# Squares of two norms added in pairs on VectorE before the mean matmul, in a hybrid decoder block

## The edit

For the MLP input's norm (B) and the final norm (F), VectorE adds the square of each odd tile to that of the even tile before it, in place and in bf16 (steps `paB`, `paF`). TensorE then does one mean matmul for a pair, 4 in place of 8 for each of these norms and chunks. ScalarE squares all 8 tiles as before, into the same two buffers; before it overwrites the even one it waits for the pair's add, and before the odd one for the pair's matmul. The matmuls of the pair stand at the odd tile; that of B is placed 0.6 us later in the list. The other two norms keep a matmul for each square.

```diff
                 if i >= 56:
                     put(end + 0.05, "sqF", s, i - 56)
-                    put(end + 3.3, "ssF", s, i - 56)
+                    if i % 2:
+                        put(end + 3.3 - 1.2, "paF", s, i - 56)
+                        put(end + 3.3, "ssF", s, i - 56)
...
                 put(end + 1.1, "sqB", c, i)
-                put(end + 2.6, "ssB", c, i)
+                if i % 2:
+                    put(end + 2.6 - 0.6, "paB", c, i)
+                    put(end + 2.6 + 0.6, "ssB", c, i)
...
+PAIRS = {"ssB": "paB", "ssF": "paF"}
...
                 def add_square(bank, kind, c, i):
 
                     n = SQ_NO[kind, c, i]
-                    e.wait_ge(a_sq, n + 1)
-                    e.matmul(bank[:], lhsT=mean1024[:], rhs=sq[n % NSQ][:], start=(i == 0), stop=(i == 7)).then_inc(p_ss, 1)
+                    if kind in PAIRS:
+                        e.wait_ge(v_pa, PA_NO[PAIRS[kind], c, i] + 1)
+                    else:
+                        e.wait_ge(a_sq, n + 1)
+                    e.matmul(bank[:], lhsT=mean1024[:], rhs=sq[n % NSQ][:], start=(i == (kind in PAIRS)), stop=(i == 7)).then_inc(p_ss, 1)
...
                 def square(kind, c, i, src):
                     n = SQ_NO[SQUARES[kind], c, i]
                     if n >= NSQ:
-                        e.wait_ge(p_ss, n + 1 - NSQ)
+                        last = SQ_STEP[n - NSQ]
+                        if last[0] in PAIRS and last[2] % 2 == 0:
+                            e.wait_ge(v_pa, PA_NO[PAIRS[last[0]], last[1], last[2] + 1] + 1)
+                        else:
+                            e.wait_ge(p_ss, SS_NO[last] + 1)
                     act(sq[n % NSQ][:], src, AF.Square).then_inc(a_sq, 1)
...
+                    elif kind in PAIRS.values():
+                        n = SQ_NO["ss" + kind[2:], c, i]
+                        e.wait_ge(a_sq, n + 1)
+                        first, second = sq[(n - 1) % NSQ][:], sq[n % NSQ][:]
+                        e.tensor_tensor(out=second, in0=first, in1=second, op=ALU.add).then_inc(v_pa, 1)
```

More of the change, by code:

```diff
@@ L272 @@
 SQUARES = {"sqA": "ssA", "sqB": "ssB", "sqF": "ssF", "sqR": "ssR"}
+PAIRS = {"ssB": "paB", "ssF": "paF"}
 SQ_NO = {(SQUARES[kind], c, i): n for n, (kind, c, i) in enumerate(p for p in PLAN if p[0] in SQUARES)}
-assert list(SQ_NO) == [p for p in PLAN if p[0] in SQUARES.values()]
+SQ_STEP = list(SQ_NO)
+PA_NO = {p: n for n, p in enumerate(p for p in PLAN if p[0] in PAIRS.values())}
+SS_NO = {p: n for n, p in enumerate(p for p in PLAN if p[0] in SQUARES.values())}
+assert [p for p in SQ_STEP if p[0] not in PAIRS or p[2] % 2] == list(SS_NO)
+assert all(SQ_NO[p] % 2 == p[2] % 2 and SQ_STEP[SQ_NO[p] ^ 1] == (p[0], p[1], p[2] ^ 1) for p in SQ_STEP if p[0] in PAIRS)
 def build():
@@ L356, in build @@
         v_gcp, v_t0 = sem("v_gcp"), sem("v_t0")
+        v_pa = sem("v_pa")
         v_wo, v_z, v_add, v_fin = sem("v_wo"), sem("v_z"), sem("v_add"), sem("v_fin")
@@ L493, in _ @@
                     elif kind == "ssB":
-                        if i == 0:
+                        if i == 1:
                             e.wait_ge(a_rsR, 2 * c + 1)
@@ L632, in _ @@
                     elif kind == "rsA":
-                        e.wait_ge(p_ss, SQ_NO["ssA", c, 7] + 1)
+                        e.wait_ge(p_ss, SS_NO["ssA", c, 7] + 1)
                         if c >= 3:
@@ L639, in _ @@
                     elif kind == "rsB":
-                        e.wait_ge(p_ss, SQ_NO["ssB", c, 7] + 1)
+                        e.wait_ge(p_ss, SS_NO["ssB", c, 7] + 1)
                         e.wait_ge(v_ysC, 4 * c + 4)
@@ L643, in _ @@
                     elif kind == "rsF":
-                        e.wait_ge(p_ss, SQ_NO["ssF", c, 7] + 1)
+                        e.wait_ge(p_ss, SS_NO["ssF", c, 7] + 1)
                         e.wait_ge(v_hnA, 8 * min(c + 3, NC))
@@ L649, in _ @@
                     elif kind == "rsR":
-                        e.wait_ge(p_ss, SQ_NO["ssR", c, 7] + 1)
+                        e.wait_ge(p_ss, SS_NO["ssR", c, 7] + 1)
                         if c > 0:
```

## The program it belongs to

```python
# x: (8, 4096, 1024) float32; D_MODEL 1024, D_FF 4096
h = rmsnorm(x, norm_mix_g);  u = h @ w_in               # 3584 columns
gate_b, gate_c, v, x_r, g = split(u)
y_conv = gate_b * causal_dwconv(gate_c * v, conv_w)     # 512 channels
y_rnn  = rg_lru(causal_dwconv(x_r, rnn_conv_w) + rnn_conv_b) * gelu(g)   # 1024 channels
x = x + concat[rmsnorm(y_conv), rmsnorm(y_rnn)] @ w_out
h = rmsnorm(x, norm_mlp_g)                              # the MLP input's norm
z = square(relu(h @ w_mlp_in));  x = x + z @ w_mlp_out
return rmsnorm(x, final_norm_g)                         # the final norm
# rmsnorm(x, g) = x * rsqrt(mean(x*x, -1) + 1e-6) * g
```

## Where the time went without the edit

| | |
|---|---|
| median of 3 runs | 1695.75 us (1695.01 to 1734.06) |
| the profiled execution's own time | 1696.4 us |
| its span on the slowest core | 1694.7 us (cores 1683.8 to 1694.7) |
| TensorE matmuls (PE) busy | 1556.1 us, 92%, x6931 |
| VectorE (DVE) busy | 1013.2 us, 60%, x1430 |
| ScalarE (ACT) busy | 884.2 us, 52%, x1505 |
| GpSimd (POOL) busy | 178.6 us, 11%, x354 |
| shares of the chain that ended last | PE 51%, ACT 14%, DVE 13%, issue 12%, DMA 5% |

### One profiled run, no edit

How to read it: one execution, slowest core, us unless ns; L and a number is a source line. 1 busy time by engine, 2 the same in 40 slices (tenths; PEclk the granted TensorE clock), 3 DMA queues, 4 the chain that set the end, 5 groups by cost and what they waited for, 6 DMA issues and landing times.

```text
span 1694.7 us, 24724 instructions; the slowest of 8 cores (1683.8 to 1694.7 us)
## 1 busy us (share of the span) xinstructions
PE 1556.1 (92%) x6931; PEld 689.2 (41%) x7072; DVE 1013.2 (60%) x1430; ACT 884.2 (52%) x1505; POOL 178.6 (11%) x354
## 2 busy tenths in 40 slices
PE   5829999899999999999999999999999999999997
PEld 1304434344344443444444443444434444344443
DVE  3844666537665476845667476663766547674444
ACT  3783666237662566535664366724766256643212
POOL 1130122001110011100110011100111001110000
PEclk9959999999999999999999999999999999999999
DMA  8998799846343462336532474334633445241632
GB/s 182 204 239 224 221 199 201 222 152 233 137 149 143 156 248 100 143 131 206 193 125 100 149 248 150 113 112 163 230 132 148 154 150 195 100 150 50 224 125 99
DMA packets 43043, 279.53 MB, mean 165 GB/s; under 512 B 4896, under 2 KB 4896, under 8 KB 13088
## 3 DMA queue, kind: packets, MB, share of 16 engines
q1 hardware_dynamic: 39168, 250.68, 41.5%
q0 software_dynamic: 3744, 27.26, 10.4%
HBM read 261.15 MB, written 44.04 MB: 180 GB/s over the span
## 4 chain that ended last, share of the span: by engine, by line
PE 51%; ACT 14%; DVE 13%; issue 12%; DMA 5%; POOL 3%; ACTq 1%; DVEq 1%; SPq 0%; another core or an unknown queue 0%; POOLq 0%
PE bank L579 15%; PE bank L591 14%; PE bank L556 10%; PE bank L524 9%; ACT s_tr L597 5%; DVE s_acc L739 4%; DMA s_fring<-wf 3%; POOL s_gl L917 3%; DVE s_acc L792 2%; ACT s_rt L597 2%; PE bank L485 2%; DVE s_z L841 2%; ACT s_a L597 2%; DVE s_ti L788 1%; DMA s_mring<-ws 1%
## 5 line engine op out<-in xcount | busy, mean ns | idle before, releaser
L591 PE MATMUL bank<-s_z,s_fring 128*128 128x512 bf16 x1997 | 473.9, 381 | 26.8 <-DVE s_z L841 17.0
L579 PE MATMUL bank<-s_hTb,s_fring 128*128 128x512 bf16 x2006 | 464.6, 379 | 9.8 <-DVE s_x L847 6.9
L524 PE MATMUL bank<-s_hTa,s_mring 128*128 128x512 bf16 x1639 | 392.5, 381 | 15.6 <-DMA s_mring<-wf 10.5
L841 DVE TENSOR_TENSOR s_z<-s_rt 128x512 bf16<-128x512 f32 x256 | 196.8, 782 | 237.1 <-ACT s_rt L597 237.0
L591 PEld LDWEIGHTS bank<-s_z,s_fring 128*128 128x128 bf16 x2048 | 200.3, 98 | 276.5 <-issue 45.4
L597 ACT ACTIVATE s_sq<-s_x 128x512 bf16<-128x512 f32 x200 | 123.7, 626 | 350.2 <-DVE s_x L832 216.3
L579 PEld LDWEIGHTS bank<-s_hTb,s_fring 128*128 128x128 bf16 x2048 | 198.7, 98 | 249.9 <-issue 15.0
L847 DVE TENSOR_TENSOR s_x<-bank,s_x 128x512 f32<-128x512 f32 x256 | 171.6, 685 | 177.4 <-PE bank L591 172.5
L524 PEld LDWEIGHTS bank<-s_hTa,s_mring 128*128 128x128 bf16 x1664 | 162.7, 98 | 215.3 <-issue 25.6
L597 ACT ACTIVATE s_rt<-bank 128x512 f32<-128x512 f32 x256 | 150.0, 589 | 123.9 <-PE bank L579 100.3
L556 PE MATMUL bank<-s_ybf,s_mring 128*128 128x512 bf16 x691 | 164.1, 384 | 6.1 <-DMA s_mring<-ws 5.4
(11 more groups left out here) (70 smaller groups left out, 1147.2 us busy)
## 6 DMA issues: line engine op xcount, KB each, us to landing
s_fring<-ws SPq DMA_DIRECT2D x112, 1024.0 KB, 6.2
s_mring<-ws SPq DMA_DIRECT2D x68, 1024.0 KB, 6.5
s_fring<-wf POOLq DMA_DIRECT2D x22, 1024.0 KB, 19.9
ws<-s_fring SPq DMA_DIRECT2D x22, 1024.0 KB, 13.9
s_x<-x SPq DMA_DIRECT2D x32, 512.0 KB, 10.4
y<-s_x SPq DMA_DIRECT2D x32, 512.0 KB, 5.6
s_mring<-wf POOLq DMA_DIRECT2D x4, 1024.0 KB, 30.6
ws<-s_mring SPq DMA_DIRECT2D x4, 1024.0 KB, 36.7
```

The costliest lines, as they stand in the source:

```text
L524: mm = e.matmul(win_bank(c, n)[:], lhsT=wv[:, k, k0:k0 + 128], rhs=hTa[:, k, :], start=(k == 0), stop=(k == 7))
L579: mm = e.matmul(bank[:], lhsT=wv[:, k, f0:f0 + 128], rhs=hTb[:, k, :], start=(k == 0), stop=(k == 7))
L591: mm = e.matmul(bank[:], lhsT=wv[:, f % 4, j * 128:(j + 1) * 128], rhs=zb[:, f, :], start=(f == 0), stop=(f == 7))
L841: e.tensor_tensor(out=zb[:, i % 8, :], in0=rt[n % NRT][:], in1=rt[n % NRT][:], op=ALU.mult).then_inc(v_z, 1)
```

## Timing with the edit

New time over old: 0.9942, so faster.

The kernel after took 1687.0 us in the median of five executions, the kernel before 1697.26 us. Executions in which one die ran at a lower granted clock are left out of every other number here, and the medians of the three that are left of each kernel are 1687.0 and 1695.75 us. The ratio is 0.9942, with a 95% interval of 0.9921 to 0.9963. In a second set of runs, on one chip, the ratio was 0.9955 (0.9942 to 0.9968).

What follows compares the result with a forecast made beforehand. The prediction took TensorE, busy for 92% of the span, to set the pace: -13.8 us for matmuls, +4 us behind W_out and +0.5 us at the end gave -9.3 us. It forecast 1686.5 us, 1681.5 to 1692.5 in 8 cases of 10.

Steps and rivals of the forecast that it cites:

- The price of a matmul: TensorE around a W_out block: a mean matmul costs about 0.22 us between starts; 64 fewer take away 13.8 us.
- The adds themselves: VectorE, 60% busy, gets 64 adds, estimated at 0.4 us each, upper bound 0.69 us; most pairs have room.
- The wait behind the last W_out tile: After each chunk's last W_out tile, the add behind a z multiply holds TensorE some 0.5 us: 8 x 0.5 = 4 us.
- The end of the program: An add between the last square and its mean matmul lengthens the tail by about 0.5 us.
- all other waits keep their lengths: Elsewhere in the kernel, other waits should keep their lengths, as the engines' order there stays.
- The fear: In both phases, VectorE held at an add with late squares delays z multiplies and residual adds: 1 us per phase, 16 phases.
- its bounds: Sum with the 0.69 us add and a 0.8 us stall behind W_out: -6.4 us.
- its slow case: VectorE's delays cost 1 us in each of 16 phases, 2 us more where square buffers go in step: 1703 us.

## Afterwards

### Why the prediction was right

**The main cause.** TensorE sets the pace, and 64 mean matmuls fewer give it back about 13.8 us; the pair adds that replace them cost about 5.4 us, for in 10 places TensorE has to wait for one. Both sizes were measured apart. (The mean span is the mean of the 8 cores' own times.) With the adds left out and 192 mean matmuls, the mean span of the cores was 13.8 us under that of the kernel before (1688.8 to 1675.0 us); with the adds in, it was 5.4 us longer (1680.4 us). With the adds in and the matmul of every pair done twice, so that TensorE again did 256, the kernel took 1699.4 us, a little more than the 1695.8 us of before. That one execution puts the matmuls at 11.6 us and the adds at 3.2 us by the mean span, so the sizes are known to about 2 us.

**The price of a matmul.** The prediction took it from the distance between two starts in the trace, 0.22 us, and not from the mean duration of the group, 0.40 us. That was right: 13.8 us for 64 is 0.216 us each (0.18 us by the doubled matmuls). With 0.40 us the sum would have been 25.6 us.

**The adds themselves.** The prediction estimated 0.4 us for an add of two bf16 tiles, without a row that has one, and 0.69 us at most; it took 0.42 us. Their 64 x 0.42 = 27 us on VectorE do not count as such: VectorE was busy for 60% of the span, and 54 of the 64 pairs were added 0.27 to 3.13 us before their matmul began; the other 10 are the waits. The Trainium skill, "VectorE: DVE Perf Modes", section "What auto-detection actually checks", says that the engine takes its 2x mode where every tensor is 16-bit with step 1, and that a tensor_tensor goes no faster than that; with the fixed part of its section on the TRN2 errata, (N+151)/0.96 for an f32 add, the estimate is (256+151)/0.96 = 424 ns, and the traces agree: 424 ns here, and 0.69 us for the z multiply of f32 tiles.

**The wait behind the last W_out tile.** The prediction said that VectorE's order, z multiply first and then the add, would hold TensorE for about 0.5 us in each of 8 chunks. The runs show 0.46 us, in 7 chunks, 3.2 us in place of 4 (from one mean matmul to the next 4.13 us in place of 3.67); the first chunk has no MLP work beside it and hence no z in front of the add. With that add alone put ahead of the z multiply, the distance was 3.67 us again and the mean span 3.3 us shorter.

**The end of the program.** An add in the last chain was to cost 0.5 us. From the last residual add to the last mean matmul it took 2.15 us after and 1.62 us before, 0.53 us more.

**What the sum had not.** The prediction held that all other waits keep their lengths. Two more are new, both after the last chunk's W_out tiles. In the final norm of the last chunk but one the residual adds and squares come late, for VectorE has multiplies of the MLP input between them on its list, and a mean matmul waits 1.21 us for the first pair; and the last pair of the same norm is added behind a z multiply, which costs 0.46 us as behind W_out. From start to start the four stalls of that stretch are 0.46, 1.37, 0.46 and 0.53 us, 2.8 us of the 2.9 us by which it is longer with the adds than without (178.2 and 175.3 us).

In the chunks ahead the cost of the adds is not the sum of their waits. A middle chunk has a stall of 0.46 us, and yet it is only 0.20 us longer than without any adds (199.75 and 199.55 us), and 0.52 us longer than with the one add ahead of the z multiply (199.23 us). So without the adds some other waits are longer. In one of the four middle chunks it is a wait for z, 0.95 us in place of 0.60; for the others no run shows the cause. In the chunk that follows these a W_in matmul waits 1.6 us for a VectorE multiply with the adds in and 1.3 us without, so that the adds do hold up other work there. In the first two chunks, while TensorE still waits for weights from memory, the adds cost 0.9 and 1.1 us by one profile of the kernel with the adds and 0.1 and 0.8 us by another; its wait for W_out's weights differs between the two (6.1 and 4.3 us), and how much is the adds' stays open. So it is partly chance that the ten stalls, 5.6 us from start to start, come so near the 5.4 us measured.

**The sum.** -13.8 + 4 + 0.5 = -9.3 us was predicted, 1686.5 us. Measured were 1687.0 us, 8.8 us under the 1695.75 us of before, and 7.7 us less than before in the second set of runs; by the mean span -13.8 + 5.4 = -8.4 us. The matmuls, the order on VectorE and the end were right as mechanisms. That the sum came so close is partly luck: the stall behind W_out was put at 0.8 us too much, which made up for some of the new waits. The fear that VectorE, held at an add in its order, would delay z multiplies and residual adds throughout did not come true: the matmuls waited for z 14.7 us in all before and 14.7 us after (mean of the cores), and the MLP's waits for its residual adds were 7.0 us both times (slowest core). Two side figures do not follow from the prediction's own terms: with its bounds the sum is -13.8 + 8 x 0.8 + 0.8 = -6.6 us and not -6.4, and its slow case, 16 + 2 us above 1686.5, is 1704.5 us and not 1703. The forecast uses neither.

### What to carry to other kernels

Where TensorE works without gaps, price a matmul by the distance between starts, and work that is moved off it by what TensorE then waits for, not by its busy time elsewhere. When a step goes into an engine's fixed order, look at what stands in front of it there: an operation that waits for a third engine passes its wait on, and moving the new step ahead of it was worth 3.3 us, where leaving the step out altogether gave 5.4 us. Where the effect is a few tenths of a per cent, the mean span of all cores and the period of a stage tell kernels apart that the slowest core's time does not.

### What the runs showed of the hardware

The idle time that the profile shows before a matmul is less than what a stall costs. The wait was shown as 0.30 us, but the starts moved apart by 0.46 us, and removing it in 7 chunks gave 3.3 us and not 2.1. The difference of 0.16 us is the part of the matmul record in front, 0.38 us long, that exceeds the 0.22 us after which the next matmul can start. The Trainium skill, "Perfetto Trace Analysis", section "Tensor Engine Instruction (MATMUL, LD_WEIGHTS)", says that the profiler estimates the end of a TensorE instruction and doesn't observe it; the rows here fit that, for records of 0.38 us start 0.22 us apart.

An in-place VectorE add with all tiles in bf16 took 0.42 us, where the z multiply of f32 tiles of the same shape took 0.69 us.
